# Five PSUM banks in one rotation, sums of squares issued one step later, final norms and loads moved

**Trace summary.** The page is one execution under the profiler, slowest core; times in us unless marked ns, Lnnn a source line. Parts: engine busy times, 40 slices in busy tenths (PEclk is TensorE's granted clock), DMA queues, the critical chain, the costliest instruction groups (busy, mean ns, idle before and its releaser), DMA issues.

```text
span 2991.3 us, 36249 instructions; the slowest of 8 cores (2959.3 to 2991.3 us)
## 1 busy us (share of the span) xinstructions
PE 2146.0 (72%) x9138; PEld 857.2 (29%) x9312; DVE 1622.7 (54%) x2301; ACT 1695.4 (57%) x2535; POOL 581.2 (19%) x552
## 2 busy tenths in 40 slices
PE   6157777676778767678778866976778777776457
PEld 2023223222233222223224322432233223222122
DVE  4157672376734766335762766376735667433441
ACT  2144674356765678763553467566775579753331
POOL 0011221112221222220120022112321123220110
PEclk9568898789889988899889989998999889988877
DMA  9978558884455211232325222522124211232232
GB/s 184 152 129 170 131 102 153 174 161 131 102 141 143 113 57 66 64 117 98 134 79 195 101 107 71 182 99 99 66 94 144 85 57 59 68 117 103 102 143 86
DMA packets 54869, 342.39 MB, mean 114 GB/s; under 512 B 6576, under 2 KB 7472, under 8 KB 30256
## 3 DMA queue, kind: packets, MB, share of 16 engines
q1 hardware_dynamic: 51696, 290.77, 29.1%
q0 software_dynamic: 2976, 49.29, 12.5%
HBM read 346.32 MB, written 87.03 MB: 145 GB/s over the span
## 4 chain that ended last, share of the span: by engine, by line
PE 38%; ACT 17%; DVE 15%; issue 14%; DMA 11%; SPq 1%; another core or an unknown queue 1%; POOL 1%; DVEq 1%; ACTq 1%; POOLq 0%
PE ps L875 12%; PE ps L886 8%; DVE gv L1277 4%; DVE gv L1273 4%; PE ps L777 4%; ACT u L1007 3%; DMA xs<-xl 3%; PE ps L743 3%; ACT lt L1015 3%; ACT pt L1023 2%; PE ps L832 2%; ACT sqr L913 2%; PE ps L859 2%; DMA wb<-s_in 2%; PE ps L828 2%
## 5 line engine op out<-in xcount | busy, mean ns | idle before, releaser
L875 PE MATMUL ps<-h,wb 128*128 128x512 bf16 x2736 | 734.9, 417 | 259.6 <-DVEq L1286 193.1
L1330 POOL TENSOR_SCALAR u<-u 128x1024 f32<-128x1024 f32 (+2 forms) x320 | 321.9, 1006 | 1679.7 <-ACT u L1007 1679.6
L1240 DVE TENSOR_TENSOR at<-u,pt 128x1024 bf16<-128x1024 f32 (+2 forms) x320 | 344.3, 1077 | 443.8 <-ACT pt L1023 422.7
L875 PEld LDWEIGHTS ps<-h,wb 128*128 128x128 bf16 x2816 | 276.7, 104 | 676.8 <-issue 454.2
L1023 ACT ACTIVATE pt<-ps 128x1024 f32<-128x1024 f32 (+2 forms) x320 | 287.1, 897 | 294.7 <-PE ps L832 292.2
L1152 DVE SCALAR_TENSOR_TENSOR acc<-hc,pvec,acc 128x512 f32<-128x512 f32 x480 | 378.7, 838 | 5.7 <-DVE gv L1277 5.7
L1273 DVE SCALAR_TENSOR_TENSOR gv<-ps,pvec,gv 128x511 f32<-128x511 f32 x352 | 262.8, 747 | 191.3 <-ACT gv L1044 177.4
L886 PE MATMUL ps<-actb,wb 128*128 128x512 bf16 x1361 | 336.9, 404 | 11.5 <-POOL actb L1342 5.4
L1342 POOL TENSOR_TENSOR actb<-gv 128x512 bf16<-128x512 f32 x176 | 231.2, 1330 | 570.4 <-ACT gv L1051 432.5
L1015 ACT ACTIVATE lt<-u 128x1024 f16<-128x1024 f32 (+2 forms) x320 | 296.0, 925 | 54.4 <-POOL u L1330 54.1
L743 PE MATMUL ps<-sqr,onesR 128*128 128x512 f32 x240 | 123.8, 550 | 262.5 <-ACT sqr L913 261.0
(11 more groups left out here) (89 smaller groups left out, 1808.8 us busy)
## 6 DMA issues: line engine op xcount, KB each, us to landing
wb<-s_up SPq DMA_DIRECT2D x88, 1024.0 KB, 4.9
wb<-s_down SPq DMA_DIRECT2D x64, 704.0 KB, 4.6
wb<-s_in SPq DMA_DIRECT2D x35, 1024.0 KB, 7.8
s_up<-w_up POOLq DMA_DIRECT2D x22, 1024.0 KB, 15.1
xp<-x SPq DMA_DIRECT2D x8, 2048.0 KB, 17.5
wb<-s_out SPq DMA_DIRECT2D x16, 1024.0 KB, 5.5
xp<-xs SPq DMA_DIRECT2D x8, 2048.0 KB, 9.4
xs<-xp SPq DMA_DIRECT2D x7, 2048.0 KB, 7.2
```

The lines of the kernel that those rows point to most:

```text
L875: ins = pe.matmul(bank(s.bank), lhsT=wv[:, k, c:c + 128], rhs=h[:, k, :], start=(k == 0), stop=(k == 7))
L1240: dve.tensor_tensor(out=at[t.n % NA][:, :, t.c0:512], in0=u[t.n % NU][:, :, t.c0:512], in1=pt[t.n % NP][:, :, t.c0:512], op=ALU.mult).then ...
L1330: pool.tensor_scalar(out=ap, in0=ap, scalar1=U_MAX, scalar2=0.0, op0=ALU.min, op1=ALU.max).then_inc(u_ok, 1)
```

**Old kernel.**

| what | before |
|---|---|
| time, median of 3 | 2984.11 us (2981.2 to 2996.06) |
| profiled execution: time, span | 2992.96 us, 2991.3 us |
| PE busy | 2146.0 us (72%) |
| ScalarE (ACT) busy | 1695.4 us (57%) |
| VectorE (DVE) busy | 1622.7 us (54%) |
| GpSimd (POOL) busy | 581.2 us (19%) |
| granted TensorE clock, mean | 0.877 |
| share of the chain: PE, ACT, DVE, issue, DMA | 38%, 17%, 15%, 14%, 11% |

**Task.**

```python
h = rmsnorm(x, g_mix[l])
p = h @ w_in[l]
a_val, a_gate, b_u, b_v, c_q, c_k, c_v = jnp.split(p, splits, axis=-1)
y_a = conformer_conv(a_val, a_gate, ...)       # causal depthwise conv, 31 taps, 256 channels
y_b = chunked_sgu(b_u, b_v, ...)               # 128x128 mixing in chunks, 256 channels
y_c = stick_breaking_attention(c_q, c_k, c_v)  # 8 heads of 64
y = jnp.concatenate([_rms(y_a), _rms(y_b), _rms(y_c)], axis=-1) * g_out[l]
x = x + y @ w_out[l]
h = rmsnorm(x, g_ffn[l])
up = causal_dwconv(h @ w_up[l], ffn_conv_w[l], ffn_conv_b[l])   # 3 taps, 5632 channels
gate, val = jnp.split(up, 2, axis=-1)
x = x + (jax.nn.silu(gate) * val) @ w_down[l]
```

**Change tried.** The score pair has no banks of its own. Banks 3 to 7 form one rotation for projections, sums and score pairs; a pair takes the next two adjacent banks that nobody holds. Each use of a bank records what must come before the next one: the count of the bank's frees, or the exp that read the scores. A sum matmul is put in the plan only when the next square, or the row that reads the sum, comes. There are three square buffers instead of two, four u buffers instead of three, and two norm rows instead of three (the sgu and attention norms share row 1 with the convolution). The two xl buffers are gone; the down stage adds the residual in gv buffers that are free then. The final norms load their first two panels before the last output projection and spread over the last up stage. The second panel of x is loaded before the weights of panel 0 are written back (keep). The casts of later weights come at other places of the plan.

```diff
-ZB, WB, AVB = 0, 2, 4
-DENSE = (5, 6, 7)
-NU, NL, NP, NA = 3, 3, 2, 2
+WB, AVB = 0, 2
+POOLED = (3, 4, 5, 6, 7)
+NU, NL, NP, NA, NSQ = 4, 3, 2, 2, 3
...
+    def flush_sum(self):
+        if self.sum:
+            self.add("sum", **self.sum)
+        self.sum = None
...
+    def use(self, bank, counted):
+        s = Slot(bank, self.over[bank], self.full[bank] + 1, self.free[bank] + 1)
         self.full[bank] += int(counted)
         self.free[bank] += 1
+        self.over[bank] = ("bank_free", s.after)
         return s
 
+    def scores(self, n):
+
+        while {POOLED[self.turn % 5], POOLED[self.turn % 5] + 1} & (self.held | {8}):
+            self.turn += 1
+        banks = self.turn_to(), self.turn_to()
+        before = [(b, self.over[b]) for b in banks]
+        for b in banks:
+            self.over[b] = ("u_raw", n + 1)
+        return banks, before
...
+    def square(self, kind, first, last, slot, **f):
+
+        self.flush_sum()
         self.add(kind, sq=self.n_sq, **f)
+        self.sum = dict(sq=self.n_sq, slot=slot, first=first, last=last)
         self.n_sq += 1
 
     def rs(self, row, slot, scale, done):
 
+        self.flush_sum()
...
 def fin_steps(p):
 
     for n in range(3):
-        p.add("xfload", q=4 + n, n=n)
+        yield from norm_steps(p, 4 + n, "fin", ("spare", n), p.spare(WB + n % 2))
+        if n == 0:
+            p.add("xfload", q=6, n=2)
         yield
-        yield
-        yield from norm_steps(p, 4 + n, "fin", ("spare", n), p.spare(ZB + n % 2))
...
     def z(i):
-        p.add("zu", q=q, t=tiles[i], need=need["kq"] if i == 0 else ())
+        tiles[i].banks, before = p.scores(tiles[i].n)
+        p.add("zu", q=q, t=tiles[i], before=before, need=need["kq"] if i == 0 else ())
         p.add("clamp", t=tiles[i])
...
-            if n_beat[0] % (3 if q == 2 else 2) == 0:
+            if n_beat[0] % (2 if q == 1 else 3) == 0:
                 cast_next()
...
     src = load_panel(p, 0, "in")
+    run(norm_in_steps(p, 0, src))
+    src = load_panel(p, 1, "in")
     p.add("keep")
-    run(norm_in_steps(p, 0, src))
...
+                if q == 1 and k % 4 == 0:
+                    cast_next()
...
-                if q == 0 and k in (5, 11, 17):
+                if q == 0 and k in (5, 13):
                     cast_next()
...
+        if not more:
+            for n in range(2):
+                p.add("xfload", q=4 + n, n=n)
...
-    for _ in ffn_up_steps(p, NQ - 1):
-        next(fin, None)
+    for k, _ in enumerate(ffn_up_steps(p, NQ - 1)):
+        if k % 15 >= 4:
+            next(fin, None)
...
-    xl = [alloc("xl%d" % i, [128, 512], F32) for i in range(2)]
...
+    def xl(q, n):
+
+        return gv[(22 * q + 18 + n % 2) % NG][:, 0, :]
...
+            def over(bank, before):
+                if before:
+                    pe.wait_ge(u_raw if before[0] == "u_raw" else bank_free[bank], before[1])
+
             def take(s):
-                if s.before:
-                    pe.wait_ge(bank_free[s.bank], s.before)
+                over(s.bank, s.before)
...
-            def add_square(f, n, first, last):
-                s = f["slot"]
-                if first:
+            def add_square(f):
+                s, n = f["slot"], f["sq"]
+                if f["first"]:
                     take(s)
                 pe.wait_ge(sq_ready, n + 1)
-                pe.matmul(bank(s.bank), lhsT=onesR[:, :], rhs=sqr[n % 2][:, :], start=first,
-                          stop=last).then_inc(sq_used, 1)
+                pe.matmul(bank(s.bank), lhsT=onesR[:, :], rhs=sqr[n % NSQ][:, :], start=f["first"],
+                          stop=f["last"]).then_inc(sq_used, 1)
...
             def zu(f):
                 t = f["t"]
                 wait_drained(pe, f["need"])
-                if t.n:
-                    pe.wait_ge(u_raw, t.n)
+                for b, before in f["before"]:
+                    over(b, before)
...
             def xlload(f):
                 n = f["n"]
                 sp.wait_ge(x_stored, 16 * f["xst"])
+                sp.wait_ge(mul_done, 22 * f["q"] + 20)
```

More of the change, by code:

```diff
@@ L51 @@
     bank: int
-    before: int
+    before: object
     full: int
@@ L79 @@
     pair: int
+    banks: tuple
 class Plan:
@@ L88, in __init__ @@
         self.free = [0] * 8
+        self.over = [None] * 8
         self.turn = 0
@@ L95, in __init__ @@
         self.n_rs = 0
-        self.rs_done = [None] * 3
+        self.rs_done = [None] * 2
         self.n_h = 0
@@ L119, in add, with turn_to @@
         self.steps.append((kind, f))
-    def slot(self, counted=True):
-        while DENSE[self.turn % 3] in self.held:
+    def turn_to(self):
+        while POOLED[self.turn % 5] in self.held:
             self.turn += 1
-        bank = DENSE[self.turn % 3]
+        bank = POOLED[self.turn % 5]
         self.turn += 1
@@ L127, in slot @@
             self.flush()
-        s = Slot(bank, self.free[bank], self.full[bank] + 1, self.free[bank] + 1)
+        return bank
+    def slot(self, counted=True):
+        return self.use(self.turn_to(), counted)
+    def use(self, bank, counted):
+        s = Slot(bank, self.over[bank], self.full[bank] + 1, self.free[bank] + 1)
         self.full[bank] += int(counted)
         self.free[bank] += 1
+        self.over[bank] = ("bank_free", s.after)
         return s
+    def scores(self, n):
[6 more added lines that the diff above has]
+        return banks, before
     def spare(self, bank):
-        s = Slot(bank, self.free[bank], self.full[bank], self.free[bank] + 1)
-        self.free[bank] += 1
-        return s
+        return self.use(bank, False)
     def hold(self):
@@ L153, in take @@
         return n
-    def square(self, kind, **f):
+    def square(self, kind, first, last, slot, **f):
+        self.flush_sum()
         self.add(kind, sq=self.n_sq, **f)
+        self.sum = dict(sq=self.n_sq, slot=slot, first=first, last=last)
         self.n_sq += 1
     def rs(self, row, slot, scale, done):
+        self.flush_sum()
         self.add("rs", row=row, r=self.n_rs, prev=self.rs_done[row], slot=slot, sq=self.n_sq, scale=scale)
@@ L172, in norm_steps @@
     for m in range(8):
-        p.square("normsq", m=m, slot=s, source=source)
+        p.square("normsq", m == 0, m == 7, s, m=m, source=source)
         yield
@@ L243, in sgu_steps @@
     for c in range(2):
-        p.square("sg5", q=q, c=c, slot=s)
+        p.square("sg5", c == 0, c == 1, s, q=q, c=c)
     yield
-    r = p.rs(2, s, 1.0 / 256, ("ysgu", 2 * (q + 1)))
+    r = p.rs(1, s, 1.0 / 256, ("ysgu", 2 * (q + 1)))
     yield
@@ L262, in conv_tail_steps @@
     for c in range(2):
-        p.square("ct1", q=q, c=c, slot=s)
+        p.square("ct1", c == 0, c == 1, s, q=q, c=c)
     yield
@@ L271, in conv_tail_steps @@
     for c in range(2):
-        p.square("ct5", q=q, c=c, slot=s)
+        p.square("ct5", c == 0, c == 1, s, q=q, c=c)
     yield
@@ L282, in yc_steps @@
     for k in range(4):
-        p.square("yc0", q=q, k=k, slot=s)
+        p.square("yc0", k == 0, k == 3, s, q=q, k=k)
     yield
-    r = p.rs(2, s, 1.0 / 512, ("yatt", 4 * (q + 1)))
+    r = p.rs(1, s, 1.0 / 512, ("yatt", 4 * (q + 1)))
     yield
@@ L315, in ffn_up_steps @@
                 p.h_last = s
-                p.add("up", q=q, g=g, which=which, pi=pi, job=n, slot=s, need=need)
+                p.add("up", q=q, g=g, which=which, pi=pi, job=n, slot=s, need=need, xl=p.n_xl)
                 p.flush()
@@ L363, in att_beats @@
         for kb in range(4 * J + 3, -1, -1):
-            tiles.append(Tile(p.n_tile, hp, kb, 128 * max(0, kb - 4 * J), kb == 4 * J + 3, kb == 0, p.n_pair))
+            tiles.append(Tile(p.n_tile, hp, kb, 128 * max(0, kb - 4 * J), kb == 4 * J + 3, kb == 0, p.n_pair, ()))
             p.n_tile += 1
@@ L453, in make_plan @@
         if q == 0:
-            src = load_panel(p, 1, "in")
             nxt = norm_in_steps(p, 1, src)
@@ L604, in build @@
     acc = alloc("acc", [128, 2, 512], F32)
-    sqr = [alloc("sqr%d" % i, [128, 512], F32R) for i in range(2)]
-    rs = [alloc("rs%d" % i, [128, 512], F32) for i in range(3)]
+    sqr = [alloc("sqr%d" % i, [128, 512], F32R) for i in range(NSQ)]
+    rs = [alloc("rs%d" % i, [128, 512], F32) for i in range(2)]
     yc = alloc("yc", [128, 4, 512], F32)
@@ L804, in zu @@
                 wait_drained(pe, f["need"])
-                if t.n:
-                    pe.wait_ge(u_raw, t.n)
+                for b, before in f["before"]:
+                    over(b, before)
                 diag = t.c0 > 0 or t.first or t.kb >= 4 * (f["q"] % 4)
                 for hh in range(2):
-                    ins = pe.matmul(bank(ZB + hh)[:, t.c0:512],
+                    ins = pe.matmul(bank(t.banks[hh])[:, t.c0:512],
                                     lhsT=kT[64 * hh:64 * hh + 64, t.hp, 128 * t.kb:128 * t.kb + 128],
@@ L814, in zu @@
                     for hh in range(2):
-                        ins = pe.matmul(bank(ZB + hh)[:, t.c0:t.c0 + 128], lhsT=maskL, rhs=identb, start=False,
```

(25 more changed lines are left out.)

**Estimate beforehand.** It took the kernel as bound by in-order queues waiting for one another, no engine full. 70 + 20 + 50 + 10 = 150 us off 2984 gives 2835; with some new waits 2845 us, range 2790 to 2910.

**Effect.** The kernel now needs 3.7% less time.

The changed kernel takes 2875.07 us (median of 4 runs, 2870.52 to 2881.46) against 2982.9 us for the kernel before (median of 4). The ratio is 0.9631 with a 95% interval of 0.9595 to 0.9666: 108 us or 3.7% less. Executions in which one die ran at a lower clock are left out of all ratios and of the times given for the experiments.

What follows compares the result with a forecast made beforehand.

Steps and rivals of the forecast that it cites:

- The tail: Last feed-forward: later sums remove nearly all 67.0 us of waits, moved norms and loads take transfers off the chain; 70 us gain.
- The middle: About 160 us of sum waits outside the last feed-forward and the opening x load; many stay, 50 us gain counted.
- The bank rotation: Projections wait 193.1 us for VectorE to drain banks; five shared banks help where attention is little; net gain 10 us.
- The strongest way to the other side: Score pairs queued behind late-drained projections stall attention 0.5 us in 320 tiles: 160 us, ending near 2995; chance of slower 0.04.
- The start: Opening of the kernel: the 34.5 us wait for x's second panel goes, but weight tiles and casts compete; 20 us gain.

**Why the prediction was right in direction and range, and where its steps failed.**

I forecast 2845 us with a range of 2790 to 2910; the kernel takes 2875 us, 0.9631 of before.

**The main cause is that each sum-of-squares matmul is issued one square later.** With only this put back, the changed kernel took 0.9976 of the time of before; with only this done, the kernel before took 0.9613. TensorE runs its matmuls in the order of the plan. A sum that stands directly behind a projection waits until ScalarE has evicted that projection and made the square, and the next projection stands behind the sum. In the last feed-forward the wait was 1.60 us in most of the turns, and a projection of 1.89 us started every 3.86 us; with late sums (issued one square later) it starts every 1.97 us in the turns without a wait. The kernel before with late sums had none of the new banks, buffers and places of norms, loads and casts, so none of these is needed for the gain. The Trainium skill, "PSUM — Partial Sum Buffer", section "Engine vs sequencer instructions", says that matmuls start and complete in program order; the traces agree, since in the turns read the projection behind a sum starts 0.33 to 0.43 us after the sum's start, never ahead of it.

**The tail.** I counted 70 us for the last feed-forward; it fell by 77.4 us, from 251.8 to 174.4. The late sums alone brought 56.0 us of that (195.8), and putting norms and loads back in their old place cost 20.6 us (195.0). The mechanism was right: the waits of sums for squares there fell from 67.0 us to 13.8. The size was met, but not by waits alone. The windows of the two traces show something that I had not counted: the busy time of TensorE (the first number behind the length) fell by 16.0 us too, at a higher granted clock (the third number from the end), and its idle time by 61.0. Before:

```profile
2716.00:2967.00 251.00, 153.59 (x542) 60.25 (x551) 100.55 (x155) 77.48 (x153) 28.84 (x22) 0.82 0.30 111
```

After:

```profile
2679.00:2853.00 174.00, 137.59 (x574) 58.35 (x573) 103.78 (x159) 79.86 (x159) 29.14 (x22) 0.91 0.45 165
```

**The middle.** I counted 50 us for about 160 us of sum waits between start and tail. From panel 2 to the feed-forward of panel 6 the kernel gained 43.1 us, and the late sums alone gained 46.6 us there, all of it. The size was about right. The waits of sums for squares fell by less in this stretch, from 103.8 to 73.4 us; the rest isn't traced to single waits.

**The bank rotation, the step with the wrong sign.** I counted a gain of 10 us, because five banks would help where there is little attention. It costs time. With the score pair back in two banks of its own the changed kernel took 0.9563 of before; the interval, 0.9488 to 0.9638, still overlaps that of the changed kernel, but the stretch beside the longest attention shows the cost clearly: 332.7 us before, 350.1 after, 329.4 with the pair fixed. In its up stage, with the common rotation, scores wait 17.2 us for VectorE's taps in 15 waits, and ScalarE, which does 151 us of work there, is busy for 77% of 196 us; with the pair fixed it is busy for 86% of 177. Of these 19 us, 8.0 are busy time of TensorE, which had a granted clock of 0.87 against 0.92. The strongest way to the other side, scores stalled behind taps at 0.5 us for each of 320 tiles (160 us), named this mechanism and missed its size: the waits of scores for VectorE's bank releases are 56.6 us in the whole span, and before the scores had waited 30.5 us for ScalarE's exp instead. The Trainium skill, "Perfetto Trace Analysis", section "Optimizing Tensor Performance", advises to rotate independent matmul groups through different PSUM banks so that evictions overlap the next matmuls. The traces agree for the projections, whose waits for a bank are 149.3 us in the common rotation and 175.9 us with the pair fixed (193.1 before), but the stretch got longer, since scores that ScalarE waits for now stand behind banks that VectorE drains late.

**The start.** I counted 20 us, for 34.5 us of waiting less a part that transfers would take back. This step failed: nearly nothing came of it. The first feed-forward does start 39.4 us earlier, and the next stretch gave 28.2 us back, which leaves 11.2 us; but late sums alone bring 8.6 us of these, so the new order of x and the new casts leave 2.6. In the stretch after the first feed-forward starts, the kernel waits for up weights, 31.0 us in two waits, while casts share the transfers. With the casts at their old places that wait was gone, and a wait of 25.0 us for an input weight tile stood one stretch earlier; the two stretches together took 498.6 us after, 494.9 with the old casts, and 501.2 with nothing but late sums. The DMA engines were busy for 0.94 and 0.91 of the two stretches after, and for 0.94 and 0.56 with the old casts, so the transfers fill the first stretch either way, and the second only where the casts are denser. The two new places work against each other: with the old order of x but the new casts the two stretches took 512.3 us, 13.7 more than after and 11.1 more than with nothing but late sums. So the early panel is worth 13.7 us beside the new casts. What the new casts cost is less sure: 3.7 us beside the early panel, and up to 11.1 beside the old order, where the comparison holds the rotation and the buffers too.

**The sum.** 150 us were counted, about 140 forecast (2984 to 2845, with some left for new waits), and 108 measured. Tail and middle came out about as counted. The shortfall is the rotation (about 20 us lost beside the longest attention, where 10 of gain were counted) and the start (11 us instead of 20, of which all but 3 come from the late sums, that were not counted there).

**What stays open.** The parts don't add up: undoing them one by one in the changed kernel costs 103 us (sums), 19 (norms) and 15 (order of x) and gains up to 20 (pair), and yet the sums alone reach the whole gain. The stretches show why in part: late sums alone lose 21.4 us in the tail against the changed kernel and win 22.3 us beside the longest attention. The changed kernel was not tried without its third square buffer, its fourth u buffer or its shared norm row, so what each of these is worth stays open. Where runs are few, the intervals are wide: 0.9503 to 0.9723 with late sums alone, and those of the kernels with the pair fixed, the norms put back and x in the old order all overlap that of the changed kernel; there the stretches decide.

**What to carry to other kernels.**

Look at a small matmul whose input another engine must still make: in an in-order queue it should stand behind the next large group, not ahead of it. That alone was worth about as much here as the whole change (0.9613 against 0.9631 of before). Before giving a short-lived tile of the pace-setting chain a place in a common rotation of banks, ask who frees the bank ahead of it: a free bank count says nothing if its owner drains slowly. And a load moved earlier in a stretch bound by transfers is worth only what is left one stretch later.

**What the runs showed that I had not expected.**

The sum waits differ by 70 us between the changed kernel (133.4) and the same kernel with prompt sums, put directly behind their squares (203.0), but the time differs by about 103 us. The pages of the two show where the rest is, prompt sums first; both have all 9312 matmuls:

```profile
span 2978.9 us, 36832 instructions; the slowest of 8 cores (2958.7 to 2978.9 us)
PE 2172.3 (73%) x9312; PEld 861.8 (29%) x9312; DVE 1623.2 (54%) x2301; ACT 1693.0 (57%) x2535; POOL 572.9 (19%) x552
...
span 2879.9 us, 36832 instructions; the slowest of 8 cores (2843.1 to 2879.9 us)
PE 2134.6 (74%) x9312; PEld 857.8 (30%) x9312; DVE 1626.0 (56%) x2301; ACT 1692.1 (59%) x2535; POOL 574.9 (20%) x552
```

Of the 99.0 us between the spans TensorE is idle for 61.3 and busy for 37.7, with the same matmuls. So the part that the waits don't explain is busy time. Two things make it up in the rows; their shares were not separated. A turn of sum and projection that starts with a wait is busy for 2.23 us (from 2775.23 to 2777.46 with prompt sums), and one that joins the turn before it takes 1.97. And the clock is lower after some of the waits: in the kernel before, a projection that followed a wait of 2.64 us took 3.40 us at a granted clock near its lower level (1.2 GHz), and the same projection 9 us later took 1.89 us at 2.4 GHz. The two stretches of that trace, with the clock as the third number from the end:

```profile
2806.90:2810.40 3.50, 3.42 (x9) 1.09 (x8) 0.00 (x0) 0.00 (x0) 1.06 (x1) 0.56 0.00 0
2816.10:2818.00 1.90, 1.87 (x9) 0.66 (x8) 0.69 (x1) 0.00 (x0) 0.00 (x0) 1.00 0.00 0
```

In the whole last feed-forward the clock was 0.82 before and 0.91 after, and TensorE's busy time fell from 153.6 to 137.6 us although the later window has more matmul records (574 against 542).
